# Recurrent pipeline: exponentials and logarithms in the middle of a ScalarE step, roots one step on, one value unit per step

### What is the reference?

```python
hqh = silu(hq) * hgrn_scale                            # per head
lf_f, k_f = hgrn2_gate(hz_f, lower_bounds[0, l])       # f = lb + (1-lb) sigmoid(z); log f, 1 - f
lf_b, k_b = hgrn2_gate(hz_b, lower_bounds[1, l])
ho_f = hgrn2_scan(hqh, k_f, lf_f, hih)
ho_b = flip(hgrn2_scan(flip(hqh), flip(k_b), flip(lf_b), flip(hih)))
ho = _rms(ho_f + ho_b) * hgrn_norm_w[l]
ho = ho.reshape(B, S, HGRN_V_W) * silu(hg)
y_hgrn = ho @ w_hgrn_o[l]
...
def step(state, xs):                                   # hgrn2_scan, chunk by chunk
    qc, kc, gc, vc = xs
    b = cumsum(gc, axis=2)
    attn = einsum('bhtsd,bhtd,bhsd->bhts', pair_dec, qc, kc)      # decay exp(b_t - b_s), causal
    intra = einsum('bhts,bhse->bhte', attn, vc)
    inter = einsum('bhtd,bhde->bhte', qc * exp(b), state)
    state = state * exp(b_last) + einsum('bhsd,bhse->bhde', kc * exp(b_last - b), vc)
    return state, intra + inter
```

### What was edited?

The lists of TensorE, ScalarE and VectorE are put in another order; no operation is added or dropped.

- ScalarE: `exponents` is split into `grow` (the first exponentials), `shrink` (the second) and `logs`; they stand behind the sigmoids of a step, ahead of the eviction of `q`, the values and the output gate. The roots of a head (`roots`, `inverse`) move from the end of its even step to the odd step after it.
- TensorE: `q` is projected ahead of the transposes or directly behind the first outputs, and from step 3 to 14 each step has one value unit, behind `q`; steps 1 and 2 have two.
- VectorE: `decayed` is split into `queries` and `keys`. In even steps the sums come ahead of the first `select`; in odd steps `queries` come ahead of `state` and `keys` behind it, and `finish` of the head before stands at the end of the odd step.

```diff
+    def h_values(i):
+
+        if i in (1, 2):
+            return [(0, 2 * i - 2), (0, 2 * i - 1)]
+        return [((i + 1) // 4, (i + 1) % 4)] if 3 <= i < 15 else []
+
...
-            u += [("v", vg, 2 * vh)] if v else []
             u += [("q", i)] if i < 16 else []
-            u += [("v", vg, 2 * vh + 1)] if v else []
+            u += [("v", vg, vu) for vg, vu in h_values(i)]
             u += [("gt", i - 2)] if 2 <= i < 18 else []
             u += [("mg", i - 16, k) for k in range(2)] if i == 16 else []
         return u + [("mg", 1, k) for k in range(2)]
...
                 project("zb", i)
+                project("q", i)
                 if h >= 0:
                     for n in range(4):
                         turn(h, n)
-                values(i, 0)
-                project("q", i)
+                values(i)
                 if h >= 0:
                     for n in range(8):
                         update(h, n)
-                values(i, 1)
                 project("gt", i - 2)
                 if h >= 0:
                     for n in range(8, 15):
@@ -976,19 +976,17 @@
                 if c:
...
-                values(i, 0)
+                project("q", i)
                 if c:
                     outputs(h, 1)
                     scores(h, 2)
-                project("q", i)
+                values(i)
                 if c:
                     outputs(h, 2)
                     scores(h, 3)
-                values(i, 1)
+                project("gt", i - 2)
                 if c:
                     outputs(h, 3)
-                project("gt", i - 2)
-                if c:
                     squares(h, 0)
                     squares(h, 1)
...
-        def exponents(i, h):
+        def roots(h):
+            for k in range(2):
+                if h > 0:
+                    e.wait_ge(*dve.after("fin", l, h - 1, k))
+                e.activation(out=h_rstd[:, k, :], in_=pt[:, (4 + 2 * k) * 512:(6 + 2 * k) * 512], func=AF.Ln, scale=1.0 / 128, bias=epsb)._wait_ge(*pe.after("hss", l, h, k)).then_inc(*act.step("rln", l, h, k))
+
+        def inverse(h):
+            for k in range(2):
+                e.activation(out=h_rstd[:, k, :], in_=h_rstd[:, k, :], func=AF.Exp, scale=-0.5)._wait_ge(*act.after("rln", l, h, k)).then_inc(*act.step("rst", l, h, k))
+
+        def grow(i):
             p = i - 1
             if 0 <= p < 16:
+                e.wait_ge(*dve.after("hD", l, p))
+                if p > 0:
+                    e.wait_ge(*dve.after("hk", l, p - 1))
                 for d in range(2):
-                    e.wait_ge(*dve.after("hD", l, p))
-                    if p > 0:
-                        e.wait_ge(*dve.after("hk", l, p - 1))
                     e.activation(out=h_E[:, d, :], in_=h_L[:, d * 1024:(d + 1) * 1024], func=AF.Exp, scale=(1.0, -1.0)[d]).then_inc(*act.step("ep", l, p, d))
                 if p % 2 == 1:
                     if p >= 5:
@@ -1080,18 +1087,17 @@
                         e.wait_ge(*dve.after("T", l, p // 2 - 2, 15, 1))
                     e.activation(out=h_mu[p // 2 % 2][:, :, 1:16], in_=h_mi[:, :, 1:16], func=AF.Exp)._wait_ge(*dve.after("mi", l, p // 2)).then_inc(*act.step("mu_", l, p // 2))
                     e.activation(out=h_mh[p // 2 % 2][:, :, 1:16], in_=h_mi[:, :, 1:16], func=AF.Exp, scale=0.5).then_inc(*act.step("mu", l, p // 2))
-            if h is not None:
-                for k in range(2):
-                    if h > 0:
-                        e.wait_ge(*dve.after("fin", l, h - 1, k))
-                    e.activation(out=h_rstd[:, k, :], in_=pt[:, (4 + 2 * k) * 512:(6 + 2 * k) * 512], func=AF.Ln, scale=1.0 / 128, bias=epsb)._wait_ge(*pe.after("hss", l, h, k)).then_inc(*act.step("rln", l, h, k))
-                for k in range(2):
-                    e.activation(out=h_rstd[:, k, :], in_=h_rstd[:, k, :], func=AF.Exp, scale=-0.5)._wait_ge(*act.after("rln", l, h, k)).then_inc(*act.step("rst", l, h, k))
+
+        def shrink(i):
+            p = i - 1
             if 0 <= p < 16:
                 for d in range(2):
                     e.wait_ge(*act.after("ep", l, p, d))
                     e.wait_ge(*act.after("lnk", l))
                     e.activation(out=h_E[:, d, :], in_=h_L[:, d * 1024:(d + 1) * 1024], func=AF.Exp, scale=(-1.0, 1.0)[d], bias=hp[:, 2, d, p // 2:p // 2 + 1])._wait_ge(*dve.after("hq", l, p)).then_inc(*act.step("em", l, p, d))
+
+        def logs(i):
+            p = i - 1
             if i < 16:
                 if p >= 0:
                     e.activation(out=h_L[:, 1024:1025], in_=h_L[:, 2048:2049], func=AF.Copy)._wait_ge(*act.after("em", l, p, 1)).then_inc(*act.step("pad", l, i))
@@ -1112,37 +1118,45 @@
                 h = (i - 3) // 2
                 if i < 16:
...
                     sigmoids(i)
+                if h >= 1:
+                    roots(h - 1)
+                grow(i)
                 if h >= 0:
                     for n in range(4):
                         d, s = n % 2, n // 2
                         e.activation(out=h_kT[d][:, s * 8:(s + 1) * 8, :], in_=ps[4 + n].bitcast(BF16).rearrange("p (a n) -> p a n", a=8), func=AF.Copy)._wait_ge(*pe.after("hkt", l, h, n)).then_inc(*act.step("kT", l, h, n))
-                values(i, 0)
+                shrink(i)
+                if h >= 1:
+                    inverse(h - 1)
+                logs(i)
                 if i < 16:
                     queries(i)
-                values(i, 1)
+                values(i)
                 if 2 <= i < 18:
                     gates(i - 2)
-                exponents(i, None)
             else:
                 h = (i - 4) // 2
                 c = h >= 0
                 if i < 16:
                     sigmoids(i)
+                grow(i)
                 if c:
                     square(h, 0)
-                values(i, 0)
+                shrink(i)
                 if c:
                     square(h, 1)
+                logs(i)
                 if i < 16:
                     queries(i)
+                values(i)
                 if c:
                     square(h, 2)
-                values(i, 1)
+                if 2 <= i < 18:
+                    gates(i - 2)
                 if c:
                     square(h, 3)
-                if 2 <= i < 18:
-                    gates(i - 2)
-                exponents(i, h if c else None)
+        roots(7)
+        inverse(7)
         for p in range(6):
             for g in range(NG):
                 if p > 0:
...
-        def decayed(p):
+        def queries(p):
             h, s = p // 2, p % 2
             if h >= 2:
                 e.wait_ge(*pe.after("o", l, h - 2, 3))
             e.wait_ge(*act.after("silq", l, p))
             e.scalar_tensor_tensor(out=h_q[h % 2][:, :, halves(h, s)], in0=h_q32[p % 2].rearrange("p (o n) -> p o n", o=1).broadcast_to([128, 2, 1024]), scalar=-HSCALE, in1=h_E, op0=ALU.mult, op1=ALU.mult)._wait_ge(*act.after("ep", l, p, 1)).then_inc(*dve.step("hq", l, p))
+
+        def keys(p):
+            h, s = p // 2, p % 2
             e.scalar_tensor_tensor(out=h_k[h % 2][:, :, halves(h, s)], in0=h_SG[p % 2], scalar=-1.0, in1=h_E, op0=ALU.add, op1=ALU.mult)._wait_ge(*act.after("em", l, p, 1)).then_inc(*dve.step("hk", l, p))
 
...
+                if more:
+                    queries(p)
                 if h >= 0:
                     state(h)
                 if more:
-                    decayed(p)
+                    keys(p)
+                if h >= 1:
+                    finish(h - 1)
             else:
                 h = (i - 4) // 2
                 c = h >= 0
-                if c:
-                    select(h, 0)
                 if more:
                     sums(p, 0)
                     sums(p, 1)
                 if c:
-                    select(h, 1)
+                    select(h, 0)
                 if more:
                     centre(p)
                 if c:
+                    select(h, 1)
+                if more:
+                    queries(p)
+                if c:
                     gated(h, 0)
                     select(h, 2)
+                if more:
+                    keys(p)
+                if c:
                     gated(h, 1)
                     select(h, 3)
                     gated(h, 2)
                     gated(h, 3)
-                if more:
-                    decayed(p)
-                if c:
-                    finish(h)
+        finish(7)
         for p in range(8):
             c = MERGE[p]
             for g in range(NG):
```

More of the change, by code:

```diff
@@ L711, in h_units @@
             u += [("zf", i), ("zb", i)] if i < 16 else []
-            vg, vh = (i - 1) // 4, (i - 1) % 4
-            v = i >= 1 and vh < 2 and vg < 4
-            u += [("v", vg, 2 * vh)] if v else []
             u += [("q", i)] if i < 16 else []
-            u += [("v", vg, 2 * vh + 1)] if v else []
+            u += [("v", vg, vu) for vg, vu in h_values(i)]
             u += [("gt", i - 2)] if 2 <= i < 18 else []
```

(16 more changed lines are left out.)

### Where does the old version spend its time?

How to read it: one execution, slowest core, us unless ns; L and a number is a source line. 1 busy time by engine, 2 the same in 40 slices (tenths; PEclk the granted TensorE clock), 3 DMA queues, 4 the chain that set the end, 5 groups by cost and what they waited for, 6 DMA issues and landing times.

```text
span 4361.5 us, 55005 instructions; the slowest of 8 cores (4343.5 to 4361.5 us)
## 1 busy us (share of the span) xinstructions
PE 3943.3 (90%) x21168; PEld 1934.4 (44%) x21168; DVE 2418.6 (55%) x3033; ACT 1845.3 (42%) x2365; POOL 583.4 (13%) x846
## 2 busy tenths in 40 slices
PE   4999999887869899999979999998887698999999
PEld 2444444454544444444434444444555444444444
DVE  4555541276664547898444555314667545379962
ACT  4332331466662215555323332315666613165541
POOL 0000001134322000111000000011243310001100
PEclk9999999988879999999989999999898899999999
DMA  5212115522108335554332211272221263265542
GB/s 132 36 20 28 25 21 88 64 25 35 28 20 139 60 41 174 59 58 75 107 65 37 33 24 23 33 102 34 35 25 25 68 109 47 37 185 56 57 85 102
DMA packets 385696, 263.57 MB, mean 60 GB/s; under 512 B 277152, under 2 KB 334880, under 8 KB 385184
## 3 DMA queue, kind: packets, MB, share of 16 engines
q0 software_dynamic: 339360, 125.33, 26.0%
q1 hardware_dynamic: 46080, 134.72, 9.5%
HBM read 327.64 MB, written 57.67 MB: 88 GB/s over the span
## 4 chain that ended last, share of the span: by engine, by line
PE 75%; DVE 9%; ACT 8%; issue 5%; DMA 2%; POOL 1%; ACTq 0%; DVEq 0%; SPq 0%; POOLq 0%
PE pt L1666 14%; PE pt L1682 7%; PE pt L534 5%; PE pt L455 5%; PE pt L579 5%; PE pt L853 4%; PE pt L461 3%; PE pt L867 3%; PE pt L1405 3%; PE pt L1408 3%; PE pt L574 3%; PE pt L553 3%; PE pt L1343 3%; PE pt L1016 2%; PE pt L1005 2%
## 5 line engine op out<-in xcount | busy, mean ns | idle before, releaser
L1666 PE MATMUL pt<-xnT,u_w 128*128 128x512 bf16 x2816 | 610.9, 380 | 3.4 <-ACT xnT L1577 3.4
L853 PE MATMUL pt<-xnT,h_w 128*128 128x512 bf16 x2048 | 469.6, 385 | 0.0
L1666 PEld LDWEIGHTS pt<-xnT,u_w 128*128 128x128 bf16 x2816 | 275.9, 98 | 336.9 <-issue 7.0
L1705 ACT ACTIVATE u_hc<-pt,prm 128x512 f32<-128x512 f32 x352 | 273.4, 779 | 252.2 <-PE pt L1666 252.1
L811 POOL TENSOR_SCALAR h_R<-h_T,h_mh 128x128 bf16<-128x128 f32 x480 | 279.9, 596 | 333.0 <-DVE h_T L1216 327.6
L853 PEld LDWEIGHTS pt<-xnT,h_w 128*128 128x128 bf16 x2048 | 199.9, 100 | 231.7 <-issue 14.2
L1682 PE MATMUL pt<-u_wdn,u_actT 128*128 128x512 bf16 x1344 | 295.3, 379 | 0.0
L455 PE MATMUL pt<-r_wv,xnT 128*128 128x512 bf16 x1024 | 237.5, 389 | 38.6 <-DMA r_wv<-w_in 16.1
L1722 DVE SCALAR_TENSOR_TENSOR u_hc<-pt,prm,u_hc 128x1023 f32<-128x1023 f32 (+1 forms) x176 | 225.8, 1283 | 53.1 <-ACT u_hc L1705 39.5
L534 PE MATMUL pt<-xnT,r_wg 128*128 128x512 bf16 x1024 | 227.5, 379 | 9.7 <-ACT r_V L593 9.7
L579 PE MATMUL pt<-r_roT,r_wro 128*128 128x512 bf16 x1024 | 231.5, 379 | 0.0
(11 more groups left out here) (257 smaller groups left out, 6975.5 us busy)
## 6 DMA issues: line engine op xcount, KB each, us to landing
u_w<-w_up POOLq DMA_DIRECT2D x88, 256.0 KB, 5.0
mret<-r_stg SPq DMA_DIRECT2D x64, 256.0 KB, 3.0
h_w<-w_in POOLq DMA_DIRECT2D x64, 256.0 KB, 6.5
h_mr<-mret SPq DMA_DIRECT2D x64, 256.0 KB, 5.7
xs<-o_yb SPq DMA_DIRECT2D x32, 512.0 KB, 3.5
d_xb<-xs SPq DMA_DIRECT2D x32, 512.0 KB, 3.9
u_wdn<-w_down POOLq DMA_DIRECT2D x44, 256.0 KB, 5.9
r_wv<-w_in POOLq DMA_DIRECT2D x8, 1024.0 KB, 12.1
```

Of the source, the lines that this page charges most:

```text
L853: r = e.matmul(ps[b + j], lhsT=h_w.tile(w)[:, k, :], rhs=xnT[:, k, g * 512:(g + 1) * 512], start=k == 0, stop=k == 7)
L1666: r = e.matmul(ps[i * 4 + g], lhsT=w[:, k, :], rhs=xnT[:, k, g * 512:(g + 1) * 512], start=k == 0, stop=k == 7)
L1705: e.activation(out=hc[i][:, g * 512:(g + 1) * 512], in_=ps[i * 4 + g], func=AF.Identity, scale=cw, bias=cb)._wait_ge(*pe.after("up", l, f, ...
```

### How long did it take before?

| What | Value |
|---|---|
| Time, median of 3 (lowest to highest) | 4366.73 us (4365.87 to 4483.23) |
| The profiled execution: time, span of its slowest core | 4363.07 us, 4361.5 us |
| TensorE, VectorE, ScalarE, GpSimd busy over the span | 90%, 55%, 42%, 13% |
| 802 to 1290 us (recurrence, layer 0): TensorE, VectorE, ScalarE busy, granted clock | 388.64, 311.42, 315.14 us, 0.87 |
| 2990 to 3480 us (recurrence, layer 1): the same | 382.81, 318.40, 316.91 us, 0.87 |
| ScalarE: two exponentials; four copies of transposed keys; two roots' logarithms | 2.01; 3.79; 2.10 us |
| ScalarE: one sigmoid, Silu or value copy of 128x1024; one square of 128x512 | 1.03; 0.60 us |
| VectorE: subtract the middle (L1202) x2; queries (L1209); keys (L1210); `finish` (L1251) x2 | 2.36; 2.29; 2.29; 2.35 us |
| TensorE: one projection unit, one head's transposes | 3.62; 3.57 us |

### What happened to the run time?

Slower: a run takes 3.1% more time than it did.

The change made the kernel slower by about 3.1%: the ratio to the kernel before is 1.0312, with a 95% interval of 1.0289 to 1.0336. The profiled execution took 4501.16 us (before: 4363.07), with a span of 4499.6 us on its slowest core (before: 4361.5). Some executions of both kernels were disturbed and are left out of every ratio; that is why the plain median of the changed kernel's executions, 4629.45 us, lies far above the 4503 us that the ratio gives.

A forecast was written before the change was run, and what follows sets the result against it. The prediction took a chain through ScalarE, the gate unit and VectorE, not TensorE, as the bound: 68.5 us a pair, 7 us more, over 7 pairs in each of 2 layers 98 us, giving 4465 us, range 4385 to 4520.

The forecast's parts named there:

- The wait for the decayed keys vanishes: Recurrence, TensorE before each head's transposes: the change removes the wait for the keys, 4.5 to 5.4 us a pair of steps.
- From the end of zb to q's eviction ScalarE needs 19.4 us: Odd step: sigmoid, roots, exponentials, key copies, logarithms, table loads and Silu add to 19.4 us; TensorE has 11 us of work there.
- The gate unit waits for that, and the last seven updates wait for the gate unit: Odd step, behind q's eviction: gate unit 3.6 us, last seven state updates 3.8, then keys 2.3 and finish 2.4.
- The loop is 66.6 us, 68.5 with the clock: Pair of steps: the summed chain takes 66.6 us, 68.5 with TensorE's pieces at the lower clock, against 61.4 before.
- Seven pairs in each layer at 7 us: Whole recurrence: 7 us more a pair, 7 pairs in each of 2 layers, 98 us in all.
- The way to no loss, a pair of 56 us: Recurrence: q evicted early enough, state walk uncut, pair about 56 us, all 4290 us; chance of within 2% was 0.30.

### Why was the prediction right?

The main cause of the measured 3.1%: the new order of ScalarE's list leaves the finished query projection in its PSUM banks for 14.4 us, behind roots, exponentials, copies and logarithms; with one value unit in each step the output-gate projection always needs those banks, and the second half of the state updates, issued behind it, holds up VectorE for 8.9 to 10.3 us in every steady odd step. With the eviction of q alone put ahead of the second exponentials, the kernel took 1.0015 times the time before (0.9962 to 1.0068), instead of 1.0312. Of the 138 us between the two profiled executions this accounts for some 118; the other 20 lie at the end of the stage and have another reason, told below.

- **Forecast of 4465 us in 4385 to 4520, slower by over 2% likeliest.** The ratio gives 4503 us. The direction and the mechanism of the main part were right; the size was 98 us where 136 were measured.
- **The wait for the decayed keys vanishes.** It did: 5.40 us before each head's transposes became 0.18. But it bought nothing, because it was one wait on a loop through three engines, and the loop became longer elsewhere.
- **From the end of zb to q's eviction ScalarE needs 19.4 us.** The trace shows 18.8 us without a gap. The list could be added up from rows of before, because no operation was new and ScalarE had no pause in it; the sum of rounded terms and the overlap of neighbours make up the 0.6 us.
- **The gate unit waits for that, and the last seven updates wait for the gate unit.** Shown by two runs. With q evicted earlier the pair of steps fell from 70.2 to 61.5 us. With the updates 8 to 14 issued ahead of the gate unit, and the gate unit as late as ever, it fell to 62.3 us. The one pair of the changed kernel whose odd gate unit doesn't need q's banks agrees: it took 58.9 us, and 58.1 before.
- **The loop is 66.6 us, 68.5 with the clock.** A steady pair took 70.2 us on average. Two terms were too small. The even step's first exponentials were put in at 2.0 us, without the table load ahead of them; ScalarE waits for the centred sums and only then loads, so another 1.28 us lie on the loop. And the lower clock cost more than the 1.9 us allowed. The timelines after, of ScalarE and then of TensorE, the gate units of two even steps:

```profile
1058.11 1.28 ACT L1083 ACT_TABLE_LOAD   x1 [8.14 <-DVE h_L L1216]
```

```profile
1000.35 5.30 PE L856 MATMUL pt<-xnT,h_w 128*128 128x512 bf16 x16 [3.46 <-ACT h_q L1048]
...
1071.59 3.61 PE L856 MATMUL pt<-xnT,h_w 128*128 128x512 bf16 x16 [3.24 <-ACT h_q L1048]
```

  Both gate units of a pair were put in at 3.6 us. Over the five steady pairs of layer 0 that of the odd step took 5.19 to 5.84 us, and that of the even step 5.30 us in three and 3.61 in two, together 2.9 us a pair more. That the roots are on the loop is shown by moving them back: 4.0 us less in a pair, for 4.15 us of work.
- **Seven pairs in each layer at 7 us.** This step failed in part. Twelve pairs added 97 us, some 8 each, and the last pair of each layer added almost nothing (1 us for both): it has no value unit, so the gate unit of its odd step takes the banks of zb and starts without a wait. The forecast counted it like the others. The forecast had no term for the two ends of the stage. At the start, 17 us were added. Steps 1 and 2 have two value units each, and the second waits for q's eviction as the gate unit does later; TensorE's timeline after, the first of these waits and the first product of the merging stage:

```profile
836.48 5.95 PE L868 MATMUL pt<-h_wv,xnT 128*128 128x256 bf16 x32 [7.15 <-ACT h_q L1048]
...
1400.33 9.07 PE L1003 MATMUL pt<-xnT,h_mw 128*128 128x512 bf16 x32 [11.91 <-DMA h_mw<-w_in]
```

  The next step has such a wait of 7.16 us. The kernel before has waits of 7.21 and 4.49 us there too, so it is not the waits alone that were added; but with q evicted early the stretch up to the first transposes took 70.1 and 71.8 us in the two layers, where it took 70.4 and 70.0 before and 78.8 and 78.6 in the changed kernel.
- **No term for the end of the stage.** 20 us were added behind the last transposes. In layer 0 the merging stage's first product waited 11.91 us for its weights, in layer 1 6.97 us, where neither waited for weights before. The change had moved the `finish` of head 6 to the end of the odd step, and so the reload of seven finished heads, 512 KB each, next to the load of these weights: 0.4 us apart in layer 0, where the weights landed after 22.6 us instead of 10.3, and 1.2 us in layer 1. Every one of the four experiments keeps that move, and in each 19 to 21 us were added here, whatever became of the pairs. That the reloads are what slows the weights is read from the trace; no run has `finish` put back.
- **VectorE's order of sums and selects is not the cause.** The forecast laid no weight on the longer wait for selected scores. With the first select put back ahead of the sums the kernel took 1.0315 times the time before, no gain, although that wait fell from 5.95 to 1.10 us.
- **The way to no loss, a pair of 56 us.** It did not come even where q was evicted early (61.5 us): there `zf` waits 4.57 us for the eviction of the values. How far the new order could go with all evictions early is open, and so is what keeping the values in pairs would have given: half of the steps would have had a gate unit that doesn't need q's banks, and neither was tried.

### What carries over to other kernels?

When a list of an in-order engine is reordered, look up for each operation moved back which buffer it frees and who needs that buffer next; an eviction is worth more than arithmetic for a later step. Then follow the buffer's next user: what stands behind it in its own list is delayed too, even if it has nothing to do with the buffer, and here that second delay carried most of the loss: with the updates issued ahead of the waiting unit, and that unit as late as ever, a pair went from 70.2 us back to the 62.3 it took before. A vanished wait is a gain only if the loop it lies on is shorter as a whole, so add up the loop over one period, table loads that start only behind a wait included, with the ends of the stage as terms of their own. And when an operation moves that releases a large transfer, look at which other transfer it will now meet.

### What did the runs show of the hardware?

A switch of ScalarE's function table cost 1.3 us. With q evicted early, the timeline of ScalarE has two switches in a row:

```profile
1065.12 3.76 ACT L1127 ACTIVATE h_kT<-pt 128x1024 bf16<-128x1024 bf16 x4
1068.90 1.28 ACT L1048 ACT_TABLE_LOAD   x1
1070.19 1.02 ACT L1048 ACTIVATE h_q<-pt 128x1024 f32<-128x1024 f32 x1
1071.24 1.28 ACT L1097 ACT_TABLE_LOAD   x1
1072.53 2.19 ACT L1097 ACTIVATE h_E<-h_L,hp 128x1024 f32<-128x1024 f32 x2
```

From the end of one operation to the start of the next it is 1.31 us at 1068.88 and 1.32 us at 1071.21. The Trainium skill, ScalarE: Activation LUTs, section What ACT_TABLE_LOAD costs, gives 1283 ns for the load and 1380 ns more for a drain, 2.66 us in all. The load agrees with the trace; the drain does not show in it as added time, and the measurement decides. At 1.3 us a switch, the four more in a pair still left it 8.7 us shorter.

TensorE's clock can make a wait dearer than its length. Behind a wait of 6.49 us the next unit took 5.84 us at a granted clock of 0.61, and behind one of 7.15 us 5.95 us at 0.60, where such units take 3.62 and 3.66 us at full clock. Shorter waits had no single price: behind 3.46 us a unit took 5.30 us at 0.67, and behind 3.24 us, one pair of steps later, 3.61 us at 1.00.
